# A streaming-encoder block: the gated stage's order of squares, norms and weight splits rearranged

### What is the reference?

```python
def rms_norm(x, g):
    return x * lax.rsqrt(jnp.mean(x * x, axis=-1, keepdims=True) + EPS) * g

x = x + 0.5 * swiglu(rms_norm(x, ff1_norm), ff1_w_gate, ff1_w_up, ff1_w_down)
h = rms_norm(x, mix_norm)
proj = h @ w_in                                   # q | k | v | u
attn = banded_sink_attention(q, k, v, sink)       # (1024, 512)
# S5 state space layer on u gives y (1024, 512), then
z = jax.nn.gelu(y)
ssm = z * jax.nn.sigmoid(z @ w_glu + b_glu)       # (1024, 512)
mixed = jnp.concatenate([rms_norm(attn, attn_out_norm), rms_norm(ssm, ssm_out_norm)], axis=-1)
x = x + mixed @ w_out
x = x + 0.5 * swiglu(rms_norm(x, ff2_norm), ff2_w_gate, ff2_w_up, ff2_w_down)
return rms_norm(x, final_norm)
```

### Which lines change?

`GATED` gets another order. The split of the first `w_out` unit leaves the list and is done ahead of it, right after the split of the second GLU unit, on ScalarE and on VectorE. The attention tiles are scaled earlier in relation to the GLU steps, the SSM squares 3 to 7 later in relation to them, and the third `w_out` unit is split after the reciprocal roots of the SSM norm instead of before the last two attention tiles. On TensorE the sums of the attention norm come after GLU tile 3 instead of 2, and the spread of the SSM norm after output tile 3 instead of 4.

```diff
 GATED = ([("S", N_ATT, i) for i in range(4)] + [("G", 0), ("S", N_ATT, 4), ("S", N_ATT, 5), ("G", 1)]
-         + [("S", N_ATT, 6), ("S", N_ATT, 7), ("W", 0), ("G", 2), ("R", N_ATT, 0), ("R", N_ATT, 1)]
-         + [("S", N_SSM, 0), ("S", N_SSM, 1), ("G", 3), ("S", N_SSM, 2), ("G", 4), ("W", 1), ("S", N_SSM, 3), ("G", 5)]
-         + [("S", N_SSM, 4), ("A", N_ATT, 0), ("A", N_ATT, 1), ("G", 6), ("A", N_ATT, 2), ("A", N_ATT, 3)]
-         + [("S", N_SSM, 5), ("G", 7), ("S", N_SSM, 6), ("S", N_SSM, 7), ("A", N_ATT, 4), ("A", N_ATT, 5), ("W", 2)]
-         + [("A", N_ATT, 6), ("A", N_ATT, 7), ("R", N_SSM, 0), ("R", N_SSM, 1)] + [("A", N_SSM, i) for i in range(8)])
+         + [("S", N_ATT, 6), ("S", N_ATT, 7), ("G", 2), ("S", N_SSM, 0), ("G", 3), ("R", N_ATT, 0), ("R", N_ATT, 1)]
+         + [("S", N_SSM, 1), ("G", 4), ("A", N_ATT, 0), ("A", N_ATT, 1), ("S", N_SSM, 2), ("G", 5)]
+         + [("A", N_ATT, 2), ("A", N_ATT, 3), ("S", N_SSM, 3), ("W", 1), ("G", 6), ("A", N_ATT, 4), ("A", N_ATT, 5)]
+         + [("S", N_SSM, 4), ("S", N_SSM, 5), ("G", 7), ("A", N_ATT, 6), ("A", N_ATT, 7)]
+         + [("S", N_SSM, 6), ("S", N_SSM, 7), ("R", N_SSM, 0), ("R", N_SSM, 1), ("W", 2)]
+         + [("A", N_SSM, i) for i in range(8)])
@@ TensorE
         for o in range(8):
             glu(o)
-            if o == 2:
+            if o == 3:
                 norm_sum(N_ATT, 0)
                 norm_sum(N_ATT, 1)
             elif o == 5:
@@
             if i == 1:
                 norm_sum(N_SSM, 0)
                 norm_sum(N_SSM, 1)
-            elif i == 4:
+            elif i == 3:
                 norm_spread(N_SSM, 0)
                 norm_spread(N_SSM, 1)
@@ ScalarE
         split_hi(U_GLU + 1, [(state_done, 4)], loads_until(U_GLU + 1))
+        split_hi(U_OUT, [(o_ready, 8)], loads_until(U_OUT))
@@
             elif kind == "W":
                 u = U_OUT + at_[0]
-                split_hi(u, [(glu_out, 4 * at_[0]) if at_[0] else (o_ready, 8)], loads_until(u))
+                split_hi(u, [(glu_out, 4 * at_[0])], loads_until(u))
@@ VectorE
         split_lo(U_GLU + 1, U_GLU + 2)
+        split_lo(U_OUT, U_OUT + 1)
         for kind, *at_ in GATED:
```

### What does the profiler show before the change?

The page is one execution under the profiler, slowest core; times in us unless marked ns, Lnnn a source line. Parts: engine busy times, 40 slices in busy tenths (PEclk is TensorE's granted clock), DMA queues, the critical chain, the costliest instruction groups (busy, mean ns, idle before and its releaser), DMA issues.

```text
span 1683.7 us, 21907 instructions
## 1 busy us (share of the span) xinstructions
PE 1620.9 (96%) x7540; PEld 1331.5 (79%) x7540; DVE 1097.1 (65%) x1697; ACT 721.6 (43%) x1319; POOL 550.1 (33%) x968
## 2 busy tenths in 40 slices
PE   7999999999999999999688899999999999999998
PEld 5778888888888887887466688788888888888886
DVE  5866667767678978313775547865666555668765
ACT  6444444343434446223466434534343434344452
POOL 4004788877767775100444332000000000000012
PEclk8999999999999999999888999999999999999999
DMA  6345334333696444424932035223222332785443
GB/s 210 123 100 104 113 127 164 120 113 119 215 350 202 137 109 113 150 63 82 126 85 66 14 100 183 67 89 136 101 100 101 124 126 94 264 296 161 123 108 123
DMA packets 156246, 223.23 MB, mean 133 GB/s; under 512 B 17904, under 2 KB 96368, under 8 KB 152944
## 3 DMA queue, kind: packets, MB, share of 16 engines
q1 hardware_dynamic: 153072, 214.27, 41.6%
q0 software_dynamic: 3072, 7.62, 2.3%
HBM read 151.90 MB, written 69.96 MB: 132 GB/s over the span
## 4 chain that ended last, share of the span: by engine, by line
PE 84%; DVE 7%; DMA 3%; ACT 3%; issue 2%; POOL 1%; SPq 1%; POOLq 0%; DVEq 0%; ACTq 0%
PE bank L1058 27%; PE bank L1059 27%; PE bank L1060 27%; DMA Mt<-k_scratch 1%; DVE hblo L2126 1%; DVE ws_lo L2090 1%; DVE htmp L2037 1%; DMA ebs<-eb_scratch 1%; POOL ssq L2645 1%; PE bank L1219 1%; PE bank L1081 0%; SPq L1017 0%; SPq L1025 0%; ACT hT_hi L1555 0%; DVE d_lo L2260 0%
## 5 line engine op out<-in xcount | busy, mean ns | idle before, releaser
L1058 PE MATMUL bank<-hbhi,ws_lo 128*128 128x512 f32 x1056 | 414.0, 392 | 8.8 <-DVE ws_lo L2090 4.9
L1059 PE MATMUL bank<-hblo,ws_hi 128*128 128x512 f32 x1056 | 411.9, 390 | 0.0
L1060 PE MATMUL bank<-hbhi,ws_hi 128*128 128x512 f32 x1056 | 411.9, 390 | 0.0
L2645 POOL TENSOR_TENSOR ssq<-ssq,sqt 128x512 f32<-128x512 f32 x31 | 46.1, 1488 | 693.7 <-ACT sqt L1539 691.3
L1058 PEld LDWEIGHTS bank<-hbhi,ws_lo 128*128 128x128 f32 x1056 | 198.7, 188 | 56.2 <-issue 6.6
L1058 PE MATMUL bank<-d_hi,ws_lo 128*128 128x512 f32 x616 | 240.7, 391 | 0.0
L1060 PE MATMUL bank<-d_hi,ws_hi 128*128 128x512 f32 x616 | 239.8, 389 | 0.0
L1059 PE MATMUL bank<-d_lo,ws_hi 128*128 128x512 f32 x616 | 239.6, 389 | 0.0
L1060 PEld LDWEIGHTS bank<-hbhi,ws_hi 128*128 128x128 f32 x1056 | 198.8, 188 | 41.4
L1059 PEld LDWEIGHTS bank<-hblo,ws_hi 128*128 128x128 f32 x1056 | 198.8, 188 | 41.0 <-issue 0.5
L1607 ACT ACTIVATE loc<-bank 128x512 f32<-128x512 f32 x160 | 95.6, 597 | 254.9 <-PE bank L1060 254.9
(11 more groups left out here) (282 smaller groups left out, 2634.9 us busy)
## 6 DMA issues: line engine op xcount, KB each, us to landing
b_scratch<-loc SPq DMA_DIRECT2D x42, 1024.0 KB, 7.4
d_in<-b_scratch SPq DMA_DIRECT2D x154, 256.0 KB, 3.1
raw2a<-in_ff_w_up_dram SPq DMA_DIRECT2D x44, 512.0 KB, 4.9
loc<-in_ff_w_gate_dram SPq DMA_DIRECT2D x36, 512.0 KB, 4.8
x_scratch<-xT SPq DMA_DIRECT2D x4, 2048.0 KB, 10.4
dw_lo_place<-in_ff_w_down_dram SPq DMA_DIRECT2D x8, 1024.0 KB, 7.7
xT<-x_scratch SPq DMA_DIRECT2D x8, 1024.0 KB, 6.4
x_in<-in_x_dram SPq DMA_DIRECT2D x8, 512.0 KB, 6.8
```

The source lines that it names most:

```text
L1058: nc.tensor.matmul(o, wl, rh, start=first, stop=False, skip_group_check=chain)
L1059: nc.tensor.matmul(o, wh, rl, start=False, stop=False, skip_group_check=chain)
L1060: return nc.tensor.matmul(o, wh, rh, start=False, stop=last, skip_group_check=chain)
L2645: pool.tensor_tensor(ssq_of(norm, h), ssq_of(norm, h), sqt_of(norm, a), ALU.add).then_inc(ssq_done, 1)
```

### How fast was the old version?

| what | value |
|---|---|
| time, median of 3 runs | 1686.89 us (1685.38 to 1686.89) |
| the profiled execution | 1685.38 us, span 1683.7 us |
| TensorE busy | 1620.9 us, 96% of the span |
| VectorE, ScalarE, GpSimd busy | 1097.1, 721.6, 550.1 us |
| TensorE's mean granted clock | 0.982 of full speed |
| chain that ended last, by engine | PE 84%, DVE 7%, DMA 3%, ACT 3%, issue 2%, POOL 1% |

### Faster or slower?

The kernel now needs 0.59% more time.

The changed kernel takes 1695.36 us (median of six runs) against 1686.89 us: the ratio is 1.0059, 95% interval 1.0038 to 1.0080. The profiled execution took 1692.54 us, its span 1690.9 us.

A forecast was written before the change was run, and what follows sets the result against it. The prediction took TensorE to bound this stretch, so only its pauses could move the end. Its terms, 2.2 + 4.9 - 1.3 = 5.8 us on 1686.9, gave 1692.7 us, between 1688.0 and 1697.0, with chance 0.74 for slower.

The forecast's parts named there:

- the early split wins nothing: Before the attention norm's sums: TensorE's 3.44 us pause is not won back, as weights land late; stage put at +0.7 us.
- the way to a faster kernel that the prediction named: Both norms' sums in before TensorE asks: 3.4 and 3.3 us come back, end about 1683.8 us; chance of faster 0.06.
- What the late SSM squares cost: At the SSM sums: squares behind the last attention tiles start them about 2.2 us later, the first stage included.
- What the third unit's split costs: After the SSM sums: TensorE waits for both norms and the split, 3.7 + 1.2 = 4.9 us.
- What the earlier spread gives back: Before the SSM half of the output projection: spread one tile earlier removes the third pause, 1.3 us.

### Why was the prediction right in its direction and short by a third in its size?

**The main cause.** The changed kernel is slower by 8.5 us in the medians (ratio 1.0059), and its gated stage, from the first GLU matmul to the first finished output tile, is longer by 8.6 us (79.43 against 70.84 us), because two steps that let TensorE go on were put behind steps that could wait. The last four SSM squares and the last gate came in between and behind the last four attention tiles, so that TensorE waited 8.1 us for the SSM sums, where it had waited 3.6 us in two pieces. And the third output unit was split behind the SSM norms, which themselves need those sums, so that TensorE waited another 3.3 us right after them. With the squares and the gate ahead of those tiles and the split ahead of those norms, in the changed kernel, its stage fell to 71.91 us and its ratio to 0.9995 (0.9978 to 1.0012).

**That the early split wins nothing: right.** The prediction took the first pause, before the attention sums, as not won back, since the first unit's weights arrive late: it put this part at +0.7 us. In the changed kernel ScalarE stood 2.34 us waiting for that transfer, the pause before the last attention sums was 3.76 us (3.44 before), with another of 0.48 us ahead of the first, and TensorE reached the attention norm's spread 0.99 us later. With the early split and the later attention sums alone in the kernel before, the stage took 71.42 us, +0.6 us. So the way to a faster kernel that the prediction named, both norms' sums in before TensorE asks for them, did not come about.

**What the late SSM squares cost: mis-sized.** This is the term that failed. The prediction had the SSM sums start 2.2 us later than the second of them had before, the early split's 0.7 us included. Counted from the first GLU matmul, they started 5.5 us later (47.90 against 42.40) and ended 7.2 us later. Three things were left out or taken too low. The second output unit's split also came late, behind four attention tiles, and TensorE waited 1.13 us for it, a term that the prediction did not have; no run moved that split back. The chain to the last square is a row of handovers: attention tiles 4 and 5 on VectorE and ScalarE, squares 4 and 5 and the last gate's tanh on ScalarE, the gate on VectorE, tiles 6 and 7 on both, squares 6 and 7, and two additions on GpSimd (2.48 us); the prediction went by the length of single steps, and gave the chain only 1.5 us beyond the early split's 0.7. And in the kernel before, the first of the two SSM sums had been done (1.05 us for its eight matmuls, at 928.79) before the long pause, which was one for the last attention tile and not for squares, while in the changed kernel both hang on the same last addition and stand behind the pause, 3.57 us together. With the last four squares and the last gate put ahead of the last four attention tiles, the wait fell from 8.11 to 2.70 us.

**What the third unit's split costs: right in kind, taken too high.** The prediction added the time of the norms after the sums and the split itself, 3.7 + 1.2 = 4.9 us. It was 3.29 us, since the first half's norm ran on VectorE (938.85 to 940.6) while TensorE was still at the second half's sums (up to 940.22); in the kernel before, from which the 3.7 us were read, both norms ran behind the sums. With the split alone moved ahead of the norms, the stage fell by 3.3 us to 76.10 us.

**What the earlier spread gives back: right, a little low.** Predicted were 1.3 us, the wait for the SSM tiles. From the first matmul of output tile 2 to the first addition, the changed kernel was 2.07 us shorter: the wait for those tiles, 1.5 us in two pieces, is gone from its list of waits, and the rest was not taken apart.

**The sum.** 2.2 + 4.9 - 1.3 = 5.8 us stood against 7.2 + 3.4 - 2.1 = 8.6 us in the trace (rounded; the three terms are the steps of TensorE's timeline). The term for the sums was too low by 5.0 us, the term for the split too high by 1.5, the gain too low by 0.8. The last two errors took back part of the first, so the total came out closer than its largest term by luck.

**The clock adds 0.7 us.** Before, TensorE did the first SSM sum at a granted clock of 1.00 (2.4 GHz), its eight matmuls in 1.05 us, and the second, after standing still, at 0.50 (1.2 GHz), in 1.84 us; in the changed kernel both come after the pause at 0.50, in 3.57 us instead of 2.89. The restart costs the same in both, though the pause is longer now: from the first matmul after the sums to the spread, three tiles took 945.35 - 934.81 = 10.54 us before, two took 951.25 - 943.51 = 7.74 us in the changed kernel, and the difference is one tile at full rate to within 0.1 us (12 matmuls of 0.227 us, 2.7 us). TensorE's matmuls there start 0.43 us apart at 0.50, then 0.227 us apart at 1.00 (0.228 us in the changed kernel). The Trainium skill, "TensorE: Matmul & The Clock Gate", section "Wait — 56ns, not 53.3ns?", gives 426.7 and 215.7 ns for matmuls of 512 columns at 1.2 and 2.4 GHz; the trace agrees with the first and is some 5% above the second.

**What stays open.** Moving both orders back left the stage 1.1 us above that of the kernel before; the early split with the later attention sums alone cost 0.6 us, and the rest was not taken apart. In that trace TensorE still waits 1.2 us for the second unit's low part and 1.0 us for the third's, which the kernel before does not, while its 1.5 us for the SSM tiles are gone. Whether the attention pause of 3.4 to 3.8 us can be won at all was not tried.

### What carries over to other kernels?

Where several in-order engines share one list of steps, rank the steps by which one the bottleneck engine asks for next, and by how much still has to follow them on other engines. Here TensorE's SSM sums needed both the last attention tile, scaled by 932.85 us, and the last square, which a gate went ahead of and additions on GpSimd followed, up to 936.60 us; with the last four squares and the gate put ahead, the wait fell by 5.4 us and the stage by 3.8. Work that needs nothing from a wait, such as a weight split, belongs ahead of the step that waits (moved there it gave 3.3 us), and not behind it. To make a preparation earlier, first look when its data land: the split that was moved ahead waited 2.34 us for its transfer.

### What did the runs show that was not expected?

One pause can hand its gain to the next: with the squares moved ahead, the wait before the sums fell by 5.4 us but the stage only by 3.8, as the wait behind them grew from 3.29 to 4.48 us and the restart at the lower clock by another 0.4 us. And the GLU stage of this one-core kernel began anywhere from 888.75 to 896.25 us after the start of the span in the profiles of six kernels, although nothing ahead of it differs between them; with such a spread a difference of 3 us can be read from one stage's trace, and hardly from the total.
